# Odd weight chunks issued by ScalarE, squares of x moved to ScalarE and TensorE, and a ring of 12288 columns

## What was changed

The odd chunks, from the first that reuses a place of the ring on, are issued by ScalarE on its own DMA queue, inside its walk through the chunks; SyncE keeps the even ones, x and the rest. The squares of x are made by ScalarE, one piece every third chunk from chunk 7 on, and TensorE sums them over the partitions with a matrix of ones, so that each partition receives every token's sum. VectorE picks the wanted ones with the identity and the fold matrix; GpSimd keeps the power of -1/2. The matmul that doubled the rows of `rstd` is gone. The ring grows from 10240 to 12288 columns. The room for it comes from `tok`, which has one buffer in place of two (so a block leaves PSUM only once the block before it is turned), and from the squares, which use the memory of `gate`. The core of the diff:

```diff
@@ -172,10 +171,12 @@
     return places, np.maximum.accumulate(free).tolist()
 
 
-RAW_COLS, HI_COLS = 10240, 6144
+RAW_COLS, HI_COLS = 12288, 6144
 RAW_AT, RAW_FREE = ring([k.width for k in CHUNKS], RAW_COLS)
 HI_AT, HI_FREE = ring([k.width if k.kind != "compress" else 0 for k in CHUNKS], HI_COLS)
 assert all(c - free < LANDED for c, free in enumerate(RAW_FREE))
+BY_ACT = [c for c in range(N) if c % 2 and RAW_FREE[c]]
+BY_ACT_AT = [min(c - 5, next(n for n in range(N) if HI_FREE[n] >= RAW_FREE[c] or n == c)) for c in BY_ACT]
 
 
 
@@ -184,7 +185,8 @@
 CMP_TURN = 17
 X_PIECES = 8
 XK = KT // X_PIECES
-SS_AT = 25
+SQ_AT, SQ_EVERY = 7, 3
+MS_AT = SQ_AT + SQ_EVERY * (X_PIECES - 1) + 3
 K_SQ, K_SUM, K_NORM, K_TURN = 6, 8, 12, 14
 
 CMP_QK, CMP_BIAS, CMP_EXP, CMP_WEIGHT, CMP_TURNED, CMP_COPY = (CMP_AT + n for n in (28, 31, 48, 51, 57, 60))
@@ -250,11 +252,10 @@
     kc_rs = early("kc_rs", [KVH * NC, 1])
 
     kvh = sized("kvh", [P, 2, TT, 4 * HD])
-    gate = sized("gate", [P, 2, KT, OWN])
-    tok_at = region(4 * 2 * WIDTH)
-    tok = view("tok", tok_at, [P, 2, WIDTH])
-    x_sq = view("x_sq", tok_at, [P, XK * T])
-    x_sum = view("x_sum", tok_at + 4096, [P, XK * T])
+    gate_at = region(4 * 2 * KT * OWN)
+    gate = view("gate", gate_at, [P, 2, KT, OWN])
+    x_sq = view("x_sq", gate_at, [P, 2, XK * T])
+    tok = sized("tok", [P, WIDTH])
     q_t = sized("q_t", [P, H, OWN])
     k_t = sized("k_t", [P, 2, 2, T])
     kc_t = sized("kc_t", [P, KVH * NC])
@@ -391,9 +391,10 @@
             load_x(0)
             sp.dma_start(vec[:], small).then_inc(vec_landed, 16)
             for c in range(N):
-                if RAW_FREE[c]:
-                    sp.wait_ge(weights_free, RAW_FREE[c])
-                sp.dma_start(raw[:, raw_place(c)], source(c)).then_inc(landed(c)[0], 16)
+                if c not in BY_ACT:
+                    if RAW_FREE[c]:
+                        sp.wait_ge(weights_free, RAW_FREE[c])
+                    sp.dma_start(raw[:, raw_place(c)], source(c)).then_inc(landed(c)[0], 16)
                 if c % 2 == 0 and c // 2 + 1 < X_PIECES:
                     load_x(c // 2 + 1)
                 if c == 2 * X_PIECES:
@@ -420,19 +421,9 @@
                 return g.tensor_tensor(dst, src, neg_half[0:src.shape[0], 0:1].to_broadcast(list(src.shape)), ALU.pow)
 
 
-            for i in range(X_PIECES):
-                pool.wait_ge(x_landed[i], 16)
-                piece = x[:, i * XK:(i + 1) * XK, :].rearrange("p k t -> p (k t)")
-                if i == 0:
-                    g.tensor_tensor(x_sum[:], piece, piece, ALU.mult).then_inc(sum_done, 1)
-                else:
-                    pool.wait_ge(sum_done, i)
-                    g.tensor_tensor(x_sq[:], piece, piece, ALU.mult).then_inc(sq_done, 1)
-                    pool.wait_ge(sq_done, i)
-                    g.tensor_tensor(x_sum[:], x_sum[:], x_sq[:], ALU.add).then_inc(sum_done, 1)
             pool.wait_ge(const_set, 2)
             pool.wait_ge(ms_done, 1)
-            power(rstd[:], row_ms[:]).then_inc(rstd_done, 1)
+            power(row_rs[:], row_ms[:]).then_inc(rstd_done, 1)
             for i in range(2):
                 pool.wait_ge(q_ms_done, i + 1)
                 power(q_rs[:, 4 * i:4 * i + 4], q_ms[:, 4 * i:4 * i + 4]).then_inc(q_rstd, 1)
@@ -466,23 +457,29 @@
                     a.activation(act[:, k, :, 0], x[:, k, :], ACT.Copy, scale=vec[:, V_NORM + k:V_NORM + k + 1]).then_inc(
                         act_hi, 1)
 
+            def square_x(i):
+                if i >= 2:
+                    se.wait_ge(ss_psum, i - 1)
+                a.activation(x_sq[:, i % 2, :], x[:, i * XK:(i + 1) * XK, :].rearrange("p k t -> p (k t)"),
+                             ACT.Square).then_inc(sq_done, 1)
+
             def leave(b):
                 se.wait_ge(weights_free, END[b] + 1)
-                if b >= 2:
-                    se.wait_ge(block_turned, b - 1)
+                if b:
+                    se.wait_ge(block_turned, b)
                 src = ps[:, PAIR_OF[b] * NH, :]
                 if b in B_US:
                     a.activation(u[:, B_US.index(b), 0:BANK], src[0:NEAR], ACT.Copy, scale=rstd[0:NEAR, 0:1]).then_inc(
                         left_first, 1)
                 elif unscaled(b):
...
@@ -581,6 +578,13 @@
                     norm_hi(act_pos[c])
                 if c < N:
                     split_hi(c)
+                for n, at in zip(BY_ACT, BY_ACT_AT):
+                    if c == at:
+                        se.wait_ge(weights_free, RAW_FREE[n])
+                        a.dma_start(raw[:, raw_place(n)], source(n)).then_inc(landed(n)[0], 16)
+                for i in range(X_PIECES):
+                    if c == SQ_AT + SQ_EVERY * i:
+                        square_x(i)
                 for b in range(BLOCKS):
                     if c == END[b] + LEAVE:
                         leave(b)
@@ -760,6 +766,28 @@
             def mean_plus_eps(dst, src, n):
                 return v.tensor_scalar(dst, src, 1.0 / n, EPS, ALU.mult, ALU.add)
 
+            def mean_squares():
+
+                dve.wait_ge(ss_psum, X_PIECES)
+                dve.wait_ge(tab_landed, 16)
+                token = tmp[:].rearrange("p (t h n) -> p t h n", t=TT, h=2)
+                for h in range(2):
+                    sums = ps[:, SIDE, h * T:(h + 1) * T]
+                    m = v.tensor_tensor(token[:, :, h, :], sums.rearrange("p (t n) -> p t n", t=TT),
+                                        ident.unsqueeze(1).to_broadcast([P, TT, P]), ALU.mult)
+                m.then_inc(ss_step, 1)
+                dve.wait_ge(ss_step, 1)
+                v.reduce_sum(row_ms[:, 0:TT], tmp[:].rearrange("p (t n) -> p t n", t=TT), AX.X).then_inc(ss_step, 1)
+                dve.wait_ge(ss_step, 2)
+                own = tmp[:, 0:2 * OWN].rearrange("p (h n) -> p h n", h=2)
+                for h in range(2):
+                    m = v.tensor_tensor(own[:, h, :], ps[:, SIDE, h * T + HALO:h * T + NEAR], fold[:, 0:OWN], ALU.mult)
+                m.then_inc(ss_step, 1)
+                dve.wait_ge(ss_step, 3)
+                v.reduce_sum(row_ms[:, TT:TT + 1], tmp[:, 0:2 * OWN], AX.X).then_inc(ss_step, 1)
+                dve.wait_ge(ss_step, 4)
+                mean_plus_eps(row_ms[:], row_ms[:], D).then_inc(ms_done, 1)
+
             def place_positions():
 
 
@@ -860,12 +888,8 @@
                     norm_lo(act_pos[c])
                 if c < N:
                     split_lo(c)
-                if c == SS_AT + 2:
-                    dve.wait_ge(ss_psum, 1)
-                    mean_plus_eps(row_ms[:], ps[:, SIDE, 0:2], D).then_inc(ms_done, 1)
-                if c == SS_AT + 5:
-                    dve.wait_ge(dup_psum, 1)
-                    v.tensor_copy(rstd2[:], ps[:, SIDE, 2:3]).then_inc(rstd2_done, 1)
+                if c == MS_AT:
+                    mean_squares()
                 for b in range(BLOCKS):
                     if c == END[b] + LEAVE:
                         leave(b)
@@ -1029,6 +1053,14 @@
                                    stop=(k.kv_kt == KT - 1 and i == 2))
                 m.then_inc(weights_free, 1)
 
+            def sum_squares(i):
+
+                pe.wait_ge(sq_done, i + 1)
+                for n in range(XK // 2):
+                    m = mm(ps[:, SIDE, :], ones[:], x_sq[:, i % 2, n * BANK:(n + 1) * BANK], start=(i == 0 and n == 0),
+                           stop=(i == X_PIECES - 1 and n == XK // 2 - 1))
+                m.then_inc(ss_psum, 1)
+
             def turn(b):
                 pe.wait_ge(left_first, b + 1)
                 pe.wait_ge(left_second, b + 1)
@@ -1097,19 +1129,9 @@
             for c in range(N + TAIL):
                 if c < N:
                     multiply(c)
-                if c == SS_AT:
-
-                    pe.wait_ge(sum_done, X_PIECES)
-                    for t in range(TT):
-                        for k in range(XK):
-                            m = mm(ps[:, SIDE, t:t + 1], x_sum[:, k * T + t * P:k * T + (t + 1) * P], ones[:],
-                                   start=(k == 0), stop=(k == XK - 1))
-                    m.then_inc(ss_psum, 1)
-                if c == SS_AT + 3:
-                    pe.wait_ge(rstd_done, 1)
-                    pe.wait_ge(tab_landed, 16)
-                    mm(ps[:, SIDE, 2:3], tab[:, C_DUP:C_DUP + P], rstd[:, 0:1], start=True, stop=True).then_inc(
-                        dup_psum, 1)
+                for i in range(X_PIECES):
+                    if c == SQ_AT + SQ_EVERY * i + 1:
+                        sum_squares(i)
                 for b in range(BLOCKS):
                     if c == END[b] + TURN:
                         (turn_last if b == LAST_BLOCK else turn)(b)
```

More of the change, by code:

```diff
@@ L80 @@
 C_DISTC = C_DIST + T
-C_DUP = C_DISTC + NC
-C_SLOPE = C_DUP + P
+C_SLOPE = C_DISTC + NC
 C_PAIR = C_SLOPE + PAIRS
@@ L275, in trunk @@
     vec = sized("vec", [P, V_END])
-    ones = sized("ones", [P, 1])
+    ones = sized("ones", [P, P])
```

(42 more changed lines are left out.)

## What the kernel has to compute

```python
def rms_norm(x, g):
    xf = x.astype(jnp.float32)
    y = xf * lax.rsqrt(jnp.mean(xf * xf, axis=-1, keepdims=True) + EPS)
    return (y * g.astype(jnp.float32)).astype(x.dtype)
...
    h = rms_norm(x, norm_g)
    proj = h @ w_in
...   # pooling mixer, sparse attention, sigmoid gates
    y = gm[:, :, 0] * (pool_out @ w_pool_up) + gm[:, :, 1] * (nsa_out @ w_nsa_up)
    return x + (y.astype(x.dtype) @ w_out)
```

## The kernel as it stood

| | kernel before |
|---|---|
| time, median of 3 runs | 1350.02 us |
| the profiled execution's own time | 1352.54 us |
| its span on the slowest core | 1350.8 us |
| spans of the 8 cores | 1343.2 to 1350.8 us |
| busy: TensorE, VectorE, ScalarE, GpSimd | 1161.5, 1060.7, 907.4, 56.6 us |
| moved by DMA | 435.41 MB, mean 322 GB/s |
| the chain that ended last, by share | DMA 46%, PE 28%, DVE 15%, ACT 8% |

### One profiled run, no edit

The page is one execution under the profiler, slowest core; times in us unless marked ns, Lnnn a source line. Parts: engine busy times, 40 slices in busy tenths (PEclk is TensorE's granted clock), DMA queues, the critical chain, the costliest instruction groups (busy, mean ns, idle before and its releaser), DMA issues.

```text
span 1350.8 us, 13554 instructions; the slowest of 8 cores (1343.2 to 1350.8 us)
## 1 busy us (share of the span) xinstructions
PE 1161.5 (86%) x4986; PEld 854.4 (63%) x4986; DVE 1060.7 (79%) x922; ACT 907.4 (67%) x905; POOL 56.6 (4%) x29
## 2 busy tenths in 40 slices
PE   3699999989999999899999999998886877887776
PEld 2577776767787767677777766655554644544444
DVE  6977777777577887887888887787787777888886
ACT  4556666666466766767677676776776667676765
POOL 6600000000000000000000000000000000000000
PEclk9799999999999999999999999999898999999999
DMA  8789999999999999999999999999999999999996
GB/s 277 217 288 313 342 330 334 337 336 337 330 313 342 330 328 339 335 330 335 332 338 331 330 341 333 336 333 327 317 324 312 301 329 336 332 335 332 337 334 211
DMA packets 105858, 435.41 MB, mean 322 GB/s; under 512 B 11760, under 2 KB 12224, under 8 KB 105792
## 3 DMA queue, kind: packets, MB, share of 16 engines
q1 hardware_dynamic: 105792, 434.55, 96.9%
HBM read 433.97 MB, written 0.52 MB: 322 GB/s over the span
## 4 chain that ended last, share of the span: by engine, by line
DMA 46%; PE 28%; DVE 15%; ACT 8%; issue 2%; SPq 0%; ACTq 0%; DVEq 0%
DMA raw<-weights 41%; PE ps L1013 14%; DVE w_lo L662 11%; PE ps L1027 8%; ACT w_hi L461 7%; DMA raw<-w_out 5%; DVE act L668 2%; PE ps L1000 2%; PE ps L1049 2%; PE ps L964 1%; PE ps L1046 0%; PE ps L1185 0%; PE ps L1176 0%; ACT gate L527 0%; DVE tmp L737 0%
## 5 line engine op out<-in xcount | busy, mean ns | idle before, releaser
L662 DVE TENSOR_TENSOR w_lo<-raw,w_hi 128x1024 fp32r<-128x1024 f32 (+1 forms) x711 | 960.1, 1376 | 262.9 <-ACT w_hi L461 259.2
L461 ACT ACTIVATE w_hi<-raw 128x1024 fp32r<-128x1024 f32 (+1 forms) x711 | 826.8, 1176 | 389.5 <-DMA raw<-weights 321.0
L1013 PE MATMUL ps<-w_hi,act 128*128 128x512 f32 x896 | 307.7, 425 | 105.4 <-DVE w_lo L662 103.7
L1013 PE MATMUL ps<-w_lo,act 128*128 128x512 f32 x896 | 283.5, 398 | 0.0
L1013 PEld LDWEIGHTS ps<-w_hi,act 128*128 128x128 f32 x896 | 154.2, 192 | 193.3 <-DVE w_lo L662 158.4
L1027 PE MATMUL ps<-w_hi,act 128*128 128x512 f32 x768 | 246.2, 402 | 0.0
L1013 PEld LDWEIGHTS ps<-w_lo,act 128*128 128x128 f32 x896 | 171.3, 191 | 39.8
L1027 PEld LDWEIGHTS ps<-w_hi,act 128*128 128x128 f32 x768 | 151.5, 199 | 28.9
L1027 PE MATMUL ps<-w_lo,act 128*128 128x512 f32 x384 | 153.2, 399 | 0.0
L1027 PEld LDWEIGHTS ps<-w_lo,act 128*128 128x128 f32 x384 | 76.6, 200 | 14.7
L1000 PE MATMUL ps<-w_hi,act 128*80 128x512 f32 x256 | 72.3, 404 | 7.1 <-DVE w_lo L662 7.0
(11 more groups left out here) (161 smaller groups left out, 608.1 us busy)
## 6 DMA issues: line engine op xcount, KB each, us to landing
raw<-weights SPq DMA_DIRECT2D x448, 512.0 KB, 10.5
raw<-weights SPq DMA_DIRECT2D x176, 768.0 KB, 9.5
raw<-w_out SPq DMA_DIRECT2D x64, 512.0 KB, 12.1
raw<-weights SPq DMA_DIRECT2D x16, 792.0 KB, 9.4
raw<-weights SPq DMA_DIRECT2D x16, 536.0 KB, 8.3
x<-x_t SPq DMA_DIRECT2D x8, 512.0 KB, 9.6
res<-x_res SPq DMA_DIRECT2D x1, 512.0 KB, 12.7
tab<-table SPq DMA_DIRECT2D x1, 336.5 KB, 8.1
```

The lines of the kernel that those rows point to most:

```text
L461: a.activation(w_hi[:, hi_place(c)], raw[:, raw_place(c)], ACT.Copy).then_inc(hi_done, 1)
L662: v.tensor_tensor(w_lo[:, raw_place(c)], raw[:, raw_place(c)], up(w_hi[:, hi_place(c)]), ALU.subtract).then_inc(split_done, 1)
L1013: m = mm(ps[:, bank + n, :], st, w[:, n * BANK:(n + 1) * BANK], start=(k.first and part == 0), stop=(k.last and part == 1))
```

## A guess before measuring

The prediction took transfers to bound the kernel from 150 us on, and VectorE's chain of waits to hold up the first 80 us. It summed 1350 - 16.5 + 3.5 = 1337 us, range 1326 to 1347 with 8 in 10.

## Measured

The kernel now needs 0.66% less time.

The changed kernel takes 1340.94 us (median of 13 runs) beside 1350.1 us for the kernel before (13 runs); the ratio is 0.9934, with a 95% interval of 0.9918 to 0.9950, so about 9 us of 1350 are gone. Medians are over all runs, a ratio leaves out the runs in which the cores of one die were plainly slowed at a lower clock, and a figure "at full clock" also leaves out every run in which some core's granted clock averaged less than 0.97.

The account below looks back on a forecast made before the run.

Parts of the forecast that it names:

- the side that was forecast: Whole kernel: faster than the kernel before, chance 0.83; within 0.2% 0.08, slower 0.09.
- The main cause: First 80 us: GpSimd's squares of x slow VectorE's low parts; moving them off lets VectorE keep up with the transfers.
- The size of the start: First 80 us: three slices with transfer holes lack 4.5, 7.3 and 4.7 us; nearly all 16.5 us come back.
- The price on TensorE: Chunks 8 to 29: 16 plain float32 matmuls of 0.59 us each add 9.5 us, of which 3.5 us are charged.
- A larger ring and a second queue can't add bytes: Steady state from 150 us: transfers are full at 332 GB/s, so ring and queue give no gain there.
- Issuing 350 chunks on ScalarE hides: ScalarE: up to 0.42 us per chunk issued, hidden because ScalarE is busy only 424 of 600 us.
- the forecast's rival to the slow side: ScalarE issues odd chunks late, five ahead; steady rate falls 1.5% over 1200 us (18 us), ending at 1355; slower 0.09.
- the forecast's 13 us: Whole kernel: the net gain from 1350 to 1337 us, 16.5 us regained at the start less 3.5 us charged.

## Review

### Why the prediction was right, and which steps were not

The forecast was 1337 us, 1326 to 1347; 1340.94 us was measured, inside the range and on the side that was forecast. The main cause is the one named: while GpSimd squared x, VectorE's low parts of x took 2.7 times as long on average (1277 against 481 ns), and the transfers fell to 181, 90 and 177 GB/s in three slices of 10 us between 30 and 80 us, where 332 is a full rate. The new norm alone, with ring and issuers as before, takes 0.9927 of the time of the kernel before, the whole gain of the change (0.9934). With the squares put back on GpSimd, ring and issuers as changed and one sum on TensorE in place of eight, the kernel still takes 0.9973 of it, and from 10 to 70 us the cores move 258 GB/s. With the squares on ScalarE instead and the same one sum they move 328.

The Trainium skill, in "SBUF — State Buffer", section "Who interferes with whom", has the mechanism: a VectorE instruction with two inputs in SBUF contends with a GpSimd instruction that reads SBUF, while ScalarE waits for no one. The traces agree: the low part of x reads x and its high part from SBUF, took 1277 ns beside GpSimd's squares, and 481 ns beside ScalarE's.

**The size of the start: right for the holes.** The forecast gave back nearly all of 16.5 us of holes. From 10 to 70 us, 12.7 us came (the mean of the cores rose from 258.8 to 329.0 GB/s), but from 70 to 150 us the rate stayed at 305 GB/s, because the new sums on TensorE made holes of their own. With seven of the eight sums left out the two stretches together gave 17.6 us (327.5 and 326.0 GB/s).

**The price on TensorE: mis-sized.** It was put at 9.5 us for 16 matmuls of 0.59 us. The profile has 32 records of 0.59 us, overlapping, and in the chain that ended last a sum of two matmuls took 1.72 to 1.81 us, about 14 us for eight sums. The row that the price came from had 16 records for 8 matmuls of the program, and that was there to be seen. Of this, 3.5 us were charged on the path, and that was somewhat too little: with seven of the eight sums left out, the cores' mean rate from 70 to 150 us was 326.0 in place of 304.8 GB/s, or 5.1 us, and the time, where every core's granted clock averaged 0.97 or more ("at full clock"), was 0.9893 of the kernel before, in place of 0.9925 and, repeated, 0.9939, or 4 to 6 us less.

**"A larger ring and a second queue can't add bytes": wrong for the ring, too kind to the queue.** A DMA share of 1.00 over 600 us hides short stretches that are not full, and outside these 600 us there are more. With ring and norm but all chunks issued by SyncE the ratio is 0.9858; the ring is worth 0.69 points, about 9 us (0.61 points at full clock). Over the eight cores its largest pieces lie from 10 to 70 us (316 to 327 GB/s, 2.1 us) and from 1000 to 1080 us (313 to 323, 2.5 us), and the 540 us of the full middle add 1.6 us (332.4 to 333.4).

**"Issuing 350 chunks on ScalarE hides": wrong.** It costs 0.76 points (0.9934 against 0.9858; 0.6 to 0.8 at full clock), about 10 us, and so eats what the ring gives. It was weighed only as busy time of ScalarE. That the issuer is the cause is shown: SyncE in one queue, made to ask for each odd chunk only when ScalarE would have come to it, kept 0.9863. ScalarE asking earlier stayed at 0.9942. All chunks by ScalarE, in one queue, came to 0.9916. So it is neither the distance of five chunks, which the forecast's rival to the slow side named, nor only having two queues. That rival also had the steady rate fall, and it didn't: on one chip the cores moved 332.5 GB/s from 400 to 940 us with either issuer. What in ScalarE's issuing costs the time stays open. The stops of ScalarE in its own work, 8.19 us in one place, are not shown to be it: SyncE stands still at the same place for up to 6.8 us, and with all chunks by ScalarE and the same stop the cores move 328 GB/s behind it. What does go with the issuer is the rate from 70 to 150 us, 298 to 305 GB/s with ScalarE and 312 to 314 with SyncE, 2 to 4 us of the loss.

The Trainium skill, "DMA: Bandwidth & Descriptors", section "Issuing engines are not separate DMA queues", says that transfers started by different engines run on the same 16 DMA engines and that a second issuer only saves the time of issuing. The runs agree that the second issuer brings no rate (332.5 GB/s from 400 to 940 us with one and with two on the same chip), and there was no time of issuing to save: in the kernel before SyncE waited 407.5 of the 500 us from 400 to 900 us for a free place.

In short: the forecast's 13 us came as -10 (norm) - 9 (ring) + 10 (ScalarE as issuer) = -9 us. The forecast had ring and issuer at nothing each; two errors of opposite sign nearly cancelled, and that the total came out so close was luck in that part.

### What to carry to other kernels

Look at what GpSimd runs beside a VectorE that sets the pace: a slow helper on an "idle" engine can more than double the time of the busy one. Give the issue of transfers to an engine that does nothing else: moved to a computing ScalarE it cost 0.6 to 0.8%, although SyncE with the same timing cost nothing that could be seen. A long stop in a trace is not yet a cause; look for the same stop in the faster kernel, and take the mean of all cores. Where transfers look full on average, look at slices of 10 or 20 us: a deeper ring pays in the few that are not.

### What I had not expected of the hardware

The eight cores end far apart, and the distance hardly tells the kernels apart. At full clock the fastest and slowest core were 9.0 us apart in the kernel before (23 runs) and 9.6 in the changed kernel (7 runs, 6.0 to 13.7; 9.0 in the repeat). With all chunks on ScalarE's queue it was 8.7 us, with all on SyncE's 6.2 and 7.9 (4 runs each), and with seven of the eight sums left out 11.6 (6 runs). The differences between these means are within what single runs of one kernel scatter. So one core's hole, read beside another kernel's core, says little: at 960 to 980 us the eight cores of the changed kernel moved 245 to 329 GB/s in one and the same run.
